# State-space loop: PSUM operands for VectorE, a lag matrix of two 64-column halves, eight output powers

### What is the reference?

```python
def s5_mixer(h, a_re, a_im, log_step, b_re, b_im, c_re, c_im, d, w_out):
    u = h.astype(f32).reshape(bsz, seqlen, SSM_GROUPS, SSM_GROUP)
    ...  # abr, abi: the discrete A; bbar: B times q
    bu_re = jnp.einsum('blgh,gph->blgp', u, bbar_re)
    bu_im = jnp.einsum('blgh,gph->blgp', u, bbar_im)
    _, _, xr, xi = lax.associative_scan(_ssm_combine, (a_r, a_i, bu_re, bu_im), axis=1)
    y = (jnp.einsum('ghp,blgp->blgh', c_re.astype(f32), xr)
         - jnp.einsum('ghp,blgp->blgh', c_im.astype(f32), xi))
    y = y.reshape(bsz, seqlen, D_MODEL) + d.astype(f32) * h.astype(f32)
    y = jax.nn.gelu(y).astype(h.dtype)
    val, gate = jnp.split(y @ w_out, 2, axis=-1)
    return val * jax.nn.sigmoid(gate)
```

### Which lines change?

- The factors of the norm (`Rn`, `RU`) are copied once to PSUM banks 2 and 0, and the products that make `u_s` and `U_s` read them there.
- GELU is applied in place in PSUM bank 7, `Gh` and `Gl` are made from there; the output uses this one bank in every turn instead of banks 7 and 0 in turn. The low part of a turn is made ahead of the next normalised input, not behind it.
- Transposes go through one PSUM bank in two halves, each with its own copy.
- `Kf` keeps only its two 64x64 diagonal blocks (128 partitions x 64 columns a lag): one mask operation over 128 partitions instead of two over 64, no zeroing in the setup, and a convolution of 16 products on 64 rows and columns instead of 8 on 128.
- `Et` holds powers 1 to 8, not 0 to 8: the lag-0 product reads the factors of C directly.

```diff
-        Et = sb("Et", [P, 2, 2, 9, 4, 16], c=s5)
+        Et = sb("Et", [P, 2, 2, 8, 4, 16], c=s5)
-        etmp = sb("etmp", [P, 2, 9, 4, 16], c=s5)
+        etmp = sb("etmp", [P, 2, 8, 4, 16], c=s5)
-        BM = sb("BM", [P, 64], c=s5)
+        pad = sb("pad", [P, 32], c=s5)
+        BM = sb("BM", [P, 2, 64], c=s5)
...
-        Kf = sb("Kf", [P, 8, P], c=s5)
+        Kf = sb("Kf", [P, 8, 64], c=s5)
...
-        def y_bank(t):
-            return 7 * (t % 2)
-                             (BM[:, :], hmask[:, 4 * P + T:4 * P + T + 64]), (NRM[:, :, :], norms),
+                             (BM[:, :, :], hmask[:, 4 * P + T:].rearrange("p (x n) -> p x n", x=2)), (NRM[:, :, :], norms),
...
             last.then_inc(s5_s["ru"], 1)
             pe.wait_ge(s5_s["abu"], 1)
 
-            def s5_transposes(t):
-                b = t % 2
-
+            def s5_transposes(t, c):
                 pe.wait_ge(s5_s["f"], t + 1)
-                if t:
-                    pe.wait_ge(s5_s["ftc"], t)
-                for c in range(2):
-                    for i in range(4):
-                        last = nc.tensor.transpose(PS[:, 1 + c, i * P:(i + 1) * P], Ft[:, b, c, i, :, :].rearrange("p j h -> p (j h)"), ident)
+                if t or c:
+                    pe.wait_ge(s5_s["ftc"], 2 * t + c)
+                for i in range(4):
+                    last = nc.tensor.transpose(PS[:, 1, i * P:(i + 1) * P], Ft[:, t % 2, c, i, :, :].rearrange("p j h -> p (j h)"), ident)
                 last.then_inc(s5_s["tr"], 1)
 
             def s5_lags(t):
                 b = t % 2
 
                 pe.wait_ge(s5_s["bb"], t + 1)
-                pe.wait_ge(s5_s["e"], t + 1)
                 if t:
                     pe.wait_ge(s5_s["kf"], t)
+                first = (BC[:, 2], nC[:, 1])
                 for c in range(2):
                     for e in range(2):
                         r = slice(64 * e, 64 * e + 64)
-                        last = mm(PS[r, 3, :], Bb[r, b, c, :], Et[r, b, c, 0:8, :, :].rearrange("p l i h -> p (l i h)"),
-                                  start=c == 0, stop=c == 1)
+                        mm(PS[r, 3, 0:64], Bb[r, b, c, :], first[c][r, 4 * t:4 * t + 4, :].rearrange("p i h -> p (i h)"),
+                           start=c == 0, stop=c == 1, skip_group_check=True)
+                pe.wait_ge(s5_s["e"], t + 1)
+                for c in range(2):
+                    for e in range(2):
+                        r = slice(64 * e, 64 * e + 64)
+                        last = mm(PS[r, 3, 64:], Bb[r, b, c, :], Et[r, b, c, 0:7, :, :].rearrange("p l i h -> p (l i h)"),
+                                  start=c == 0, stop=c == 1, skip_group_check=True)
                 last.then_inc(s5_s["kx"], 1)
 
             def s5_increments(t):
 
                 b = t % 2
-                pe.wait_ge(s5_s["ftc"], t + 1)
+                pe.wait_ge(s5_s["ftc"], 2 * t + 2)
                 pe.wait_ge(s5_s["u"], t + 1)
                 if t:
                     pe.wait_ge(s5_s["xin"], t)
...
                                       FT[:, c, i, 64 * e:64 * e + 64], U_s[:, b, 4 * e + i, :], start=True, stop=True)
                 last.then_inc(s5_s["inc"], 1)
 
-            s5_transposes(0)
+            s5_transposes(0, 0)
+            s5_transposes(0, 1)
             s5_increments(0)
             for t in range(KT):
                 b = t % 2
                 if t + 1 < KT:
-                    s5_transposes(t + 1)
+                    s5_transposes(t + 1, 0)
                 s5_lags(t)
+                if t + 1 < KT:
+                    s5_transposes(t + 1, 1)
 
                 pe.wait_ge(s5_s["xin"], t + 1)
                 if t:
...
                     for c in range(2):
                         for e in range(2):
                             r = slice(64 * e, 64 * e + 64)
-                            last = mm(PS[r, 5, i * P:(i + 1) * P], Xin[r, c, i, 0:NC_S5], Et[r, b, c, 1:9, i, :], start=c == 0, stop=c == 1)
+                            last = mm(PS[r, 5, i * P:(i + 1) * P], Xin[r, c, i, 0:NC_S5], Et[r, b, c, :, i, :], start=c == 0, stop=c == 1)
                 last.then_inc(s5_s["inter"], 1)
                 if t + 1 < KT:
                     s5_increments(t + 1)
 
                 pe.wait_ge(s5_s["kf"], t + 1)
                 pe.wait_ge(s5_s["us"], t + 1)
-                if t >= 2:
-                    pe.wait_ge(s5_s["gh"], t - 1)
-                yp = PS[:, y_bank(t), :].rearrange("p (c j) -> p c j", j=CL)
+                if t:
+                    pe.wait_ge(s5_s["gl"], t)
+                yp = PS[:, 7, :].rearrange("p (c j) -> p c j", j=CL)
                 uv = u_s[:, b, :].rearrange("p (c j) -> p c j", j=CL)
                 for l in range(CL):
-                    last = mm(yp[:, :, l:CL], Kf[:, l, :], uv[:, :, 0:CL - l], start=l == 0, stop=False, skip_group_check=True)
+                    for e in range(2):
+                        r = slice(64 * e, 64 * e + 64)
+                        last = mm(yp[r, :, l:CL], Kf[r, l, :], uv[r, :, 0:CL - l], start=l == 0, stop=False, skip_group_check=True)
                 last.then_inc(s5_s["fir"], 1)
 
                 pe.wait_ge(s5_s["yi"], t + 1)
...
                 pe.wait_ge(free_dve, p)
                 norm_sums(n, 4 * ((p + 1) % 2), ln)
 
-            pe.wait_ge(s5_s["gh"], KT - 1)
             for j in range(3):
                 product(P_SSM + j, j % 2, KT, 4, Gh, Gl, by_k=j == 0,
                         ready=(lambda k: pe.wait_ge(s5_s["gl"], k + 1)) if j == 0 else None)
...
             A(u_s[:, 0, :], yv[:, :], ACT.Exp, scale=-0.5).then_inc(nm_r0, 1)
             def s5_ft(t):
 
-                act.wait_ge(s5_s["tr"], t + 1)
                 if t:
                     act.wait_ge(s5_s["inc"], t)
-                nc.scalar.copy(FT[:, :, :, :].rearrange("p c i s -> p (c i s)"), PS[:, 1:3, :].rearrange("p b n -> p (b n)")).then_inc(s5_s["ftc"], 1)
+                for c in range(2):
+                    act.wait_ge(s5_s["tr"], 2 * t + c + 1)
+                    nc.scalar.copy(FT[:, c, :, :].rearrange("p i s -> p (i s)"), PS[:, 1, :]).then_inc(s5_s["ftc"], 1)
                 if t >= 2:
                     act.wait_ge(s5_s["kx"], t - 1)
                 nc.scalar.copy(Bb[:, t % 2].rearrange("p c (i h) -> p c i h", i=4), Ft[:, t % 2, :, :, 0, :]).then_inc(s5_s["bb"], 1)
...
                 if t + 2 < KT:
                     s5_uu(t + 2)
                 act.wait_ge(s5_s["y"], t + 1)
-                if t:
-                    act.wait_ge(s5_s["gl"], t)
-                o.link(A(yg[:, :], PS[:, y_bank(t), :], ACT.Gelu_apprx_tanh))
-                nc.scalar.copy(Gh[:, t, :], yg[:, :]).then_inc(s5_s["gh"], 1)
+                o.link(A(PS[:, 7, :], PS[:, 7, :], ACT.Gelu_apprx_tanh))
+                nc.scalar.copy(Gh[:, t, :], PS[:, 7, :]).then_inc(s5_s["gh"], 1)
                 if t == KT - 2:
 
                     split(0, half_width(0))
...
 
                 def bc(x):
                     return x.rearrange("p (i o) -> p i o", o=1).broadcast_to([P, 32, n])
-                t0 = Kf[:, :, :].rearrange("p a b -> p (a b)")[:, 0:32 * n].rearrange("p (i c) -> p i c", i=32)
+                t0 = FT[:, :, :, :].rearrange("p a b c -> p (a b c)")[:, 0:32 * n].rearrange("p (i c) -> p i c", i=32)
                 t1 = U_s[:, :, :, :].rearrange("p a b c -> p (a b c)")[:, 0:32 * n].rearrange("p (i c) -> p i c", i=32)
                 cmul(CS[:, 0, :, n:2 * n], CS[:, 1, :, n:2 * n], CS[:, 0, :, 0:n], CS[:, 1, :, 0:n],
                      bc(PW[:, 0, k, :]), bc(PW[:, 1, k, :]), t0, t1)
                 if k in (1, 3):
                     ada(4 + k // 2)
-            step(V_.memset(Kf[:, :, :], 0.0))
 
 
             dve.wait_ge(nm_mm, 8)
...
             step(V_.tensor_copy(AB_U[:, :, :].rearrange("p g a -> p (g a)"), PS[:, 1, 0:P]))
             dve.wait_ge(s5_s["ru"], 1)
             link(V_.tensor_copy(RU[:, :], PS[:, 2, 0:NC_S5]))
+            step(V_.tensor_copy(PS[:, 0, 0:NC_S5], RU[:, :]))
+            link(V_.tensor_copy(PS[:, 2, :], Rn[:, :]))
             dve.sem_inc(s5_s["abu"], 1)
             dve.wait_ge(x_in, 16)
             dve.wait_ge(xu_in, 16)
...
 
                 if t >= 2:
                     dve.wait_ge(s5_s["fir"], t - 1)
-                STT(u_s[:, t % 2, :], X[:, t, :], AB_f[:, 0, t:t + 1], Rn[:, :], ALU.mult, ALU.mult).then_inc(s5_s["xr"], 1)
+                STT(u_s[:, t % 2, :], X[:, t, :], AB_f[:, 0, t:t + 1], PS[:, 2, :], ALU.mult, ALU.mult).then_inc(s5_s["xr"], 1)
 
             def s5_uu(t):
 
                 if t >= 2:
                     dve.wait_ge(s5_s["inc"], t - 1)
-                TT(U_s[:, t % 2], XU[:, 8 * t:8 * t + 8, :], RU[:, :].rearrange("p (o c) -> p o c", o=1).broadcast_to([P, 8, NC_S5]),
+                TT(U_s[:, t % 2], XU[:, 8 * t:8 * t + 8, :], PS[:, 0, 0:NC_S5].rearrange("p (o c) -> p o c", o=1).broadcast_to([P, 8, NC_S5]),
                    ALU.mult).then_inc(s5_s["xu"], 1)
 
             def s5_kf(t):
...
```

(33 more changed lines are left out.)

### Where does the old version spend its time?

The page is one execution under the profiler, slowest core; times in us unless marked ns, Lnnn a source line. Parts: engine busy times, 40 slices in busy tenths (PEclk is TensorE's granted clock), DMA queues, the critical chain, the costliest instruction groups (busy, mean ns, idle before and its releaser), DMA issues.

```text
span 2907.3 us, 34342 instructions
## 1 busy us (share of the span) xinstructions
PE 2670.1 (92%) x14272; PEld 2176.6 (75%) x14272; DVE 1528.7 (53%) x2076; ACT 1006.1 (35%) x1318; POOL 152.3 (5%) x138
## 2 busy tenths in 40 slices
PE   1389899998998999989999999899998899899996
PEld 0356688887887888868888888688886787688885
DVE  7796645555545333265555555644336555744335
ACT  1243322223323222245554554323223544323221
POOL 3391000000000000000000000000000000000000
PEclk7689999999999999999999999999999898999998
DMA  4214354551232222222222222032221211122220
GB/s 178 73 45 182 123 196 174 206 193 65 89 129 78 97 87 105 83 78 90 66 78 76 66 78 97 31 115 101 102 87 51 73 59 58 63 111 102 102 87 29
DMA packets 43527, 283.60 MB, mean 98 GB/s; under 512 B 5985, under 2 KB 6113, under 8 KB 16754
## 3 DMA queue, kind: packets, MB, share of 16 engines
q1 hardware_dynamic: 38018, 243.15, 23.5%
q0 software_dynamic: 5360, 38.31, 3.5%
HBM read 279.35 MB, written 2.10 MB: 97 GB/s over the span
## 4 chain that ended last, share of the span: by engine, by line
PE 84%; DVE 11%; ACT 3%; issue 1%; DMA 0%; SPq 0%; DVEq 0%; ACTq 0%
PE PS L529 21%; PE PS L530 21%; PE PS L531 21%; PE PS L622 4%; PE PS L624 3%; PE PS L623 3%; DVE raw L1213 1%; PE PS L703 1%; PE PS L643 1%; PE PS L644 1%; PE PS L645 1%; PE PS L691 1%; DVE Wl L1192 1%; PE PS L683 1%; PE PS L680 1%
## 5 line engine op out<-in xcount | busy, mean ns | idle before, releaser
L529 PE MATMUL PS<-Hl,Wh 128*128 128x512 f32 x1536 | 609.6, 397 | 43.9 <-DVE Hl L1524 23.7
L530 PE MATMUL PS<-Hh,Wl 128*128 128x512 f32 x1536 | 605.5, 394 | 0.0
L531 PE MATMUL PS<-Hh,Wh 128*128 128x512 f32 x1536 | 604.6, 394 | 0.0
L863 ACT CAST Wh<-raw 128x2048 fp32r<-128x2048 f32 (+2 forms) x182 | 320.6, 1810 | 412.9 <-PE PS L531 403.5
L529 PE MATMUL PS<-Gl,Wh 128*128 128x512 f32 x1152 | 456.9, 397 | 0.0
L531 PE MATMUL PS<-Gh,Wh 128*128 128x512 f32 x1152 | 455.8, 396 | 0.0
L530 PE MATMUL PS<-Gh,Wl 128*128 128x512 f32 x1152 | 455.7, 396 | 0.0
L1192 DVE TENSOR_TENSOR Wl<-raw,Wh 128x2048 fp32r<-128x2048 f32 (+2 forms) x182 | 387.6, 2171 | 82.1 <-ACT Wh L863 82.1
L529 PEld LDWEIGHTS PS<-Hl,Wh 128*128 128x128 f32 x1536 | 293.3, 191 | 111.6 <-issue 50.3
L530 PEld LDWEIGHTS PS<-Hh,Wl 128*128 128x128 f32 x1536 | 293.4, 191 | 62.4 <-issue 1.5
L531 PEld LDWEIGHTS PS<-Hh,Wh 128*128 128x128 f32 x1536 | 292.9, 191 | 61.7
(11 more groups left out here) (384 smaller groups left out, 3325.6 us busy)
## 6 DMA issues: line engine op xcount, KB each, us to landing
raw<-wstream SPq DMA_DIRECT2D x156, 1024.0 KB, 5.2
raw<-wstream SPq DMA_DIRECT2D x64, 768.0 KB, 4.4
adab<-adaw POOLq DMA_DIRECT2D x36, 1024.0 KB, 5.4
raw<-adaw SPq DMA_DIRECT2D x12, 1024.0 KB, 4.9
raw<-wstream SPq DMA_DIRECT2D x12, 512.0 KB, 4.3
X<-xT SPq DMA_DIRECT2D x1, 2048.0 KB, 10.0
XU<-xU SPq DMA_DIRECT2D x1, 2048.0 KB, 18.4
yT<-X SPq DMA_DIRECT2D x1, 2048.0 KB, 6.3
```

Of the source, the lines that this page charges most:

```text
L529: mm(o, Wh[:, s, c0:c0 + P], xl[:, k, :], start=k == 0, stop=False)
L530: mm(o, Wl[:, s, c0:c0 + P], xh[:, k, :], start=False, stop=False)
L531: last = mm(o, Wh[:, s, c0:c0 + P], xh[:, k, :], start=False, stop=k == kt - 1)
L863: nc.scalar.copy(w_high(p, h, widths[h]), raw[:, h, 0:widths[h]]).then_inc(split_h, 1)
```

### How fast was the old version?

| | |
|---|---|
| median of 3 runs | 2911.93 us (2907.32 to 2916.4) |
| the profiled execution, its span | 2909.12 us, 2907.3 us |
| busy over the span: PE, DVE, ACT, POOL | 92%, 53%, 35%, 5% |
| start of the mask operation L1378 in the chain of waits, turns 0 to 6 | 127.47, 143.17, 159.96, 176.56, 193.47, 208.44, about 222 us |
| the same, turn 7 (after the low part of the first weight pair) | 237.77 us |
| last output product of the loop ends, first output projection begins | 246.3 us |
| zeroing of `Kf` (L1333), once, in the chain | 0.91 us |
| modulation product (L1213) in turns 0 to 3, in the chain | 4.1 to 4.4 us a turn |

### What did the forecast say?

VectorE paced turns 1 to 3, TensorE from turn 4. Savings of 12 us in turns 0 to 3, then 3 and 1.4 in turns 4 and 5, gave about 16 us less: 2896 us, range 2886 to 2905.

### What happened to the run time?

The edit hardly moved the run time (-0.22%).

| | before | after |
|---|---|---|
| median | 2911.93 us | 2906.8 us |
| time after to before | | 0.9978, 95% interval 0.9968 to 0.9987 |
| the same in five further rounds (medians 2911.28 and 2905.9 us) | | 0.9976, 0.9967 to 0.9985 |
| profiled execution, its span | 2909.12, 2907.3 us | 2904.84, 2902.9 us |
| first TensorE operation ahead of the loop starts | 106.22 us | 103.13 us |

The kernel is faster by 0.2%, some 5 to 7 us, where 16 were forecast. The loop ends 10.1 us earlier, and the rest takes 5.7 us longer in this pair of traces. One execution of the changed kernel took 8757.66 us at a mean granted clock of 0.297 of full speed and is not used in the ratio.

What follows compares the result with a forecast made beforehand.

Steps and rivals of the forecast that it cites:

- should keep up at about 13.5 us a turn: State-space loop: GpSimd has a ninth fewer elements in half its operations, loses less to VectorE, so about 13.5 us a turn.
- VectorE's own savings: Loop turns 0 to 3: three PSUM operands and one mask operation save 3.2 us a turn, 2.4 in turn 0, 12 together.
- The reading of PSUM operands as a way around GpSimd: Loop: both engines share a way into SBUF that PSUM operands avoid; 128x512 operations take 0.68 us instead of 1.46 to 1.63.
- Eight powers instead of nine: GpSimd's factors in the loop: a ninth fewer elements in half of its operations, helping it keep up; no separate saving given.
- TensorE as the limit from turn 4 on, at some 12 us a turn: Loop from turn 4: TensorE takes over from VectorE; turns 4 and 5 fall from 15.0 and 13.4 us by 3 and 1.4.
- the rival forecast: Loop convolution: non-overlapping halves take 8.4 us, TensorE sets about 16 us a turn, 2922 us; slower overall given 0.03.
- The setup: Ahead of the loop: zeroing the lag matrix leaves (0.91 us), two copies to PSUM enter (about 0.9 us).
- The end of the loop: Split, low part and last convolution at the loop's end: keeps its length.
- The rest of the kernel: Outside the eight loop turns: the other 2650 us take nothing of the change.

### Why was the prediction wrong?

It forecast 16 us less (2896 us); the kernel took 2906.8 us, 5 us less than the 2911.93 before (ratio 0.9978, 0.9968 to 0.9987). The direction was right, the size three times too big.

**The step that failed: GpSimd "should keep up at about 13.5 us a turn".** It was put down without a sum of GpSimd's own operations. The main cause of the small gain is that GpSimd, which builds the input and output factors of each turn, paces the loop in the changed kernel: VectorE ran ahead to turn 3, and in turns 4, 5 and 6 it waited 4.93, 3.26 and 6.85 us for lag products that waited for these factors. (1.5 us of the last wait are the lag products themselves, 3.25 us at the lower of TensorE's clock levels where another trace shows 1.72.) GpSimd itself waited for no other engine from 115.5 to 206.9 us. With nothing in its way it needs 14.4 us a turn (its last output factors of turns 4, 5 and 6 are ready at 178.0, 192.5 and 206.9 us), and 16 to 17 us in the turns in which VectorE also computes modulation products, whose operands all lie in SBUF. Even 13.5 us would have been more than the 12 us that the prediction gave turns 4 and 5.

The proof is a run with GpSimd's work on the output factors halved from turn 2 on, and nothing else changed. Its first output projection started at 223.4 us instead of 236.1, and it took 2887.47 us, 19.3 us less than the changed kernel; 12.7 us of that lie ahead of this point, and 4.5 behind it, where TensorE spent 19 us less at the lower of its two clock levels. So neither VectorE nor TensorE was the limit.

The number could be read in the trace before. These are operations of GpSimd that met no long one of VectorE:

```profile
118.52 1.10 POOL L1847 TENSOR_TENSOR ftmp<-QP,BC 128x512 f32<-128x512 f32 x1
...
120.88 1.27 POOL L1849 TENSOR_TENSOR Ft<-ftmp 128x512 f32<-128x512 f32 x1
...
123.35 1.17 POOL L1864 TENSOR_TENSOR etmp<-AP_,BC 128x576 f32<-128x576 f32 x1
124.59 1.40 POOL L1868 TENSOR_TENSOR Et<-etmp 128x576 f32<-128x576 f32 x1
```

Products took 1.10 us and sums 1.26 us on 512 elements, and 1.17 and 1.40 us on 576. Four products and two sums for the input factors are 6.9 us, the same for the output factors at eight ninths of their time 6.7 us, and twelve gaps of 0.08 us 1.0 us: 14.6 us a turn. The same trace shows that GpSimd was already the slower engine: its output factors of turns 1 to 6 were ready at 130.0, 147.9, 166.2, 184.6, 202.6 and 218.7 us, 16 to 18 us apart, and its lead over VectorE's mask operations shrank from 13.2 us in turn 1 to 3.2 in turn 6. A faster VectorE soon had to meet it.

"GPSIMD Engine Reference" of the Trainium skill, in "Instruction dispatch", puts an operation with two inputs at about 2.5 cycles an element, and under "Specifications" the clock at 1.2 GHz; an estimate from that page is 1.07 us for 512 elements. The trace agrees for the products, with 1.06 and 1.10 us; the sums took 0.2 us more than that, 1.26 us.

**VectorE's own savings: right.** The normalised input went from 1.63 to 0.73 us, the second input's product from 1.47 to 0.68, the low part from 1.46 to 0.68, and the mask became one operation of 0.69 instead of two. VectorE's turns 0 to 2 shrank from 15.7, 16.8 and 16.6 us to 13.0, 12.6 and 12.7, that is 2.7, 4.2 and 3.9 us less where 2.4, 3.2 and 3.2 were forecast. The gain was real and then spent on waits: VectorE's busy time from 160 to 200 us fell by 8.1 us while GpSimd's stayed at 38 us.

**The reading of PSUM operands as a way around GpSimd: right, and it counts for the other engine.** That GpSimd and not SBUF itself makes these operations long is seen in the kernel before: its last two low parts, with both operands in SBUF, ran after GpSimd had ended and took 0.69 us each, where the six before them took 1.59 to 1.89.

```profile
214.51 1.65 DVE L1416 TENSOR_TENSOR Gl<-yg,Gh 128x512 fp32r<-128x512 f32 x1
...
239.39 0.69 DVE L1416 TENSOR_TENSOR Gl<-yg,Gh 128x512 fp32r<-128x512 f32 x1
```

In the changed kernel with both normalised inputs reading SBUF again, these two operations of VectorE took 1.13 and 1.39 us, and GpSimd's factors of turn 6 came 4.1 us later, the loop's end 5.0 us later (137.1 against 131.5 to 133.0 us, a mean of 132.1, counted from the first TensorE operation; about 0.8 us of it is a last convolution of 7.15 us, against a mean of 6.31 that went with another share of the lower clock). So an operation of VectorE that leaves the shared way free is worth part of its time to GpSimd as well. "GPSIMD Engine Reference" of the Trainium skill lists in "Key points" contention with VectorE instructions that have two SBUF inputs. The traces agree, with 1.65 against 0.69 us for the low part.

**Eight powers instead of nine: undervalued.** They were seen as help for an engine that keeps up. With GpSimd building the ninth power again the factors of turn 6 came 4.3 us later and the first projection 5.1 us: as much as with the two operands back in SBUF.

**TensorE as the limit from turn 4 on, at some 12 us a turn: right as a price, never reached.** With GpSimd relieved, turns 3 to 5 took 11.5, 10.6 and 11.1 us. The convolution on 64x64 quarters took 4.16 us instead of 4.21, so the halves overlap, and the rival forecast (halves that do not overlap, 8.4 us, 2922 us in all) fell.

**The setup: forecast even, and nearly so.** The first mask operation of the loop starts at 125.8, 126.2 and 126.9 us in three traces of the changed kernel, at 127.5 and 127.8 in two of the kernel before. But the first modulation product, ahead of VectorE's edited operations, began anywhere from 20.8 to 22.5 us in six traces of kernels that share this setup. Counted from it, the changed kernel needs 0.3 to 0.7 us less: the zeroing of the lag matrix gave 0.9 us, and the two copies to PSUM took 0.23 and 0.60.

**The end of the loop: forecast unchanged, and 0.5 to 1.6 us longer.** From the mask operation of turn 6 to the first projection the kernel before took 24.3 and 24.4 us, the changed one 25.8, 25.9 and 24.9. The last convolution now starts only behind the low part of the turn before, as both use one PSUM bank (0.6 us behind the lag matrix), and it took 6.07, 7.15 and 5.72 us instead of 5.70 and 5.79; it runs partly at the lower clock.

**The rest of the kernel: taken as fixed, and it isn't.** From the first output projection to the end two traces of the kernel before took 2661.1 and 2668.0 us (the prediction's "other 2650 us" leave out the 106 us ahead of the loop), three of the changed kernel 2666.8, 2662.7 and 2668.2. It goes with how long TensorE has the lower of its two clock levels there (1.2 instead of 2.4 GHz), 139 to 163 us. So the 10 to 11 us by which the first projection comes earlier show nearly in full between executions of like mean granted clock, as a share of full speed (2909.12 against 2899.61 us at 0.958 and 0.959; 2916.34 against 2905.9 us at 0.954 and 0.955), but the medians differ by only 5.1 and 5.4 us, as the changed kernel had the higher mean clock less often (0.957 or more in 3 of 22 executions against 10 of 24). Whether that has a cause in the new length of the loop or is chance was not settled; with GpSimd's factors halved all four executions had 0.957 or more.

In the kernel before, the clock fell at the second norm in both traces: once behind its sums, which took 1.10 us, and once ahead of them, when they took 2.05 us. "TensorE: Matmul & The Clock Gate" of the Trainium skill says, in "What's actually happening", that the window of the activity monitor runs freely and doesn't start anew with a kernel. These two traces are in keeping with it.

Of the 11 us or so between the forecast and the medians, then, about 6 lie ahead of the first projection (10.1 us gained for 16: 8.5 behind the first mask operation and 1.6 ahead of it, of which 1.0 is the chance start of the first modulation product) and 5 behind it.

### What carries over to other kernels?

Where two engines are full in one stretch (39.03 and 38.20 us of 40 here), lighten one on paper and at once price a turn of the other from its undisturbed operations: the gain stops there. Look also at how far ahead of their use its results are ready; a lead that shrinks from 13.2 to 3.2 us over five turns is nearly used up. Where VectorE and GpSimd hold each other up as here, a VectorE operation moved to a PSUM operand gives time on both engines, and so may each element that GpSimd needn't compute. A gain of 10 us ahead of 2660 us of products is near to what the clock of those products moves between executions, so compare executions of like clock, or landmarks in the trace, ahead of the medians.

### What did the hardware show that was not expected?

- GpSimd loses to a long VectorE operation with SBUF operands about as much as VectorE does: its own operation of 1.27 us took 2.13, one of 1.11 us took 1.98, while the VectorE product of 1024 columns that ran beside them took 2.28 us instead of 1.22.
- VectorE's rotation product with a PSUM operand took 0.69 us with GpSimd busy (turn 3) and 0.70 us after GpSimd had ended (turn 7): not held up at all. The normalised input, which reads a tile and a per-partition factor from SBUF beside its PSUM operand, took 0.73 us.
- One and the same kernel can differ by 7 us (2909.12 and 2916.34 us) with the loop's end at the same place (246.2 and 246.6 us): almost all of it lies behind that point, together with 24 us more at the lower clock (162.9 against 139.0 us).
